# Sixteen more expert rows in each front, experts chosen one unit ahead, and VectorE adding every second V row there

### Which function is being tuned?

```python
def one_block(xb):                      # 128 tokens
    q = (xb @ wq).reshape(n, 8, 2, 64)
    s = jnp.einsum('nhpk,pmk->nhpm', q, sub_keys)
    sv, si = lax.top_k(s, 16)
    cand_s = sv[:, :, 0, :, None] + sv[:, :, 1, None, :]       # 256 candidates
    cand_i = si[:, :, 0, :, None] * 128 + si[:, :, 1, None, :]
    top_s, top_j = lax.top_k(cand_s, 16)
    e = jnp.take_along_axis(cand_i, top_j, axis=-1)            # 16 experts per head
    g = jax.nn.softmax(top_s, axis=-1)
    act = jax.nn.gelu(jnp.einsum('nd,nhkd->nhk', xb, u[e]))
    return jnp.einsum('nhk,nhkd->nd', g * act, v[e])           # u, v: (16384, 1024)
```

### What does the change do?

The constants of the plan give the first front of each layer 16 more rows (0 to 108 in place of 0 to 92, and 664 to 750 in place of 664 to 734); middle and back keep their number of rows and start 16 rows later, so that 16 rows fewer stand by themselves ahead of row 640 and at the end. For the odd rows of 0 to 89 and of 642 to 731 ScalarE makes no diagonal and TensorE no matmul: VectorE multiplies the gathered V row by the weight and adds it into `block_sum` in SBUF; at the end of these two blocks VectorE adds the PSUM sum to it, in place of ScalarE's copy. The semaphore of the V rows becomes two. The experts are chosen one unit ahead in place of two, with two steps behind each row in place of one; ahead of the first row one unit is chosen in place of two.

```diff
@@ -48,6 +48,16 @@
 ALL_ROWS = UNITS * TOPK
 U_RING, V_RING, DIAGS = 4, 4, 7
 V_LAG, DIAG_LAG = 20, 18
+
+SHARED_ROWS = ((0, 90), (642, 732))
+
+
+def added_by_dve(row):
+    return row % 2 == 1 and any(a <= row < e for a, e in SHARED_ROWS)
+
+
+def shared_block(n):
+    return any(a // BLOCK_ROWS == n for a, e in SHARED_ROWS)
 
 
 def near(n):
@@ -356,7 +366,7 @@
 
 def first_units(queries):
 
-    return queries[:1] + [("top", 0)] + queries[1:2] + [("top", 1)] + queries[2:3] + [("score", 2)] + queries[3:]
+    return queries[:1] + [("top", 0)] + queries[1:5] + [("ge", 0)] + queries[5:] + [("score", 1)]
 
 
 def whole_order():
@@ -366,19 +376,19 @@
     plan += [square] + modulation(0, 0, 4) + [turn] + heads_of_prompt(0)
     plan += blend(prompt_attention(0), modulation(0, 4, 12) + norm1(0, GROUP[1]))
     plan += [("lcv", 0)] + end[:-PH] + first_units(end[-PH:])
-    plan += weave(0, 92, heads_of(0, GROUP[1]) + first_sample_block(0))
-    plan += weave(92, 218, sample_middle(0))
-    plan += weave(218, 340, sample_back(0))
+    plan += weave(0, 108, heads_of(0, GROUP[1]) + first_sample_block(0))
+    plan += weave(108, 234, sample_middle(0))
+    plan += weave(234, 356, sample_back(0))
     plan += [("lv", 1), ("vec", 1), ("lg", 1), ("lc", 1), ("lgb", 1, 0)]
-    plan += weave(340, 408, modulation(1, 0, 10))
-    plan += weave(408, 592, norm1(1, (0, 1, 2)) + heads_of(1, (0, 1, 2)) + pooling_of(1, 0) + prompt_attention(1)
+    plan += weave(356, 424, modulation(1, 0, 10))
+    plan += weave(424, 608, norm1(1, (0, 1, 2)) + heads_of(1, (0, 1, 2)) + pooling_of(1, 0) + prompt_attention(1)
                   + tail(1, 0) + [("lcv", 1)])
-    plan += row_steps(592, 640 + 24) + [("lgb", 1, 1)]
-    plan += weave(664, 640 + 94, modulation(1, 10, 12) + norm1(1, (3, 4)) + heads_of(1, (3, 4))
+    plan += row_steps(608, 640 + 24) + [("lgb", 1, 1)]
+    plan += weave(664, 640 + 110, modulation(1, 10, 12) + norm1(1, (3, 4)) + heads_of(1, (3, 4))
                   + first_sample_block(1))
-    plan += weave(734, 858, sample_middle(1))
-    plan += weave(858, 980, sample_back(1))
-    plan += row_steps(980, ALL_ROWS + V_LAG + 2)
+    plan += weave(750, 874, sample_middle(1))
+    plan += weave(874, 996, sample_back(1))
+    plan += row_steps(996, ALL_ROWS + V_LAG + 2)
     return plan
 
 
@@ -431,8 +441,8 @@
     if kind == "fin":
         l, b = divmod(step[1], NB)
         return [(("g", 1, l, b, j), 1, step) for j in range(2)]
-    if kind == "row" and step[1] % TOPK == TOPK - 1 and step[1] // TOPK + 3 < UNITS:
-        return [(("score", step[1] // TOPK + 3), 1, ("row", step[1] + 1))]
+    if kind == "row" and step[1] % TOPK == TOPK - 1 and step[1] // TOPK + 2 < UNITS:
+        return [(("score", step[1] // TOPK + 2), 1, ("row", step[1] + 1))]
     if kind == "top":
         return [(("score", step[1]), 1, step)]
     if kind == "score":
@@ -728,7 +738,10 @@
         x_updated = Steps(sem("x_updated"), of_kind("o", "fin"))
         sum_gated = sem("peer_sum_gated")
         u_in, v_in = family("u_row_in", U_RING), family("v_row_in", V_RING)
-        u_done, v_done, tokens_ready = sem("u_rows_done"), sem("v_rows_done"), sem("tokens_ready")
+        u_done, tokens_ready = sem("u_rows_done"), sem("tokens_ready")
+        pe_rows = [r for r in range(ALL_ROWS) if not added_by_dve(r)]
+        summed = Steps(sem("v_rows_summed"), pe_rows)
+        added = Steps(sem("v_rows_added"), [r for r in range(ALL_ROWS) if added_by_dve(r)])
         idx_ready, gelu_ready, weights_ready = sem("experts_ready"), sem("gelu_ready"), sem("expert_weights_ready")
         gates_ready, diag_ready, sum_copied = sem("gates_staged"), sem("diagonals_ready"), sem("peer_sum_copied")
         top_ready, gexp_ready = sem("top_ready"), sem("gate_exp_ready")
@@ -737,7 +750,7 @@
         def position(key):
 
             unit = key[1]
-            return when[("row", (unit - 3) * TOPK + TOPK - 1)] if unit > 2 else -1
+            return when[("row", (unit - 2) * TOPK + TOPK - 1)] if unit > 1 else -1
 
         def chunk_in(ch):
             return weights_in[chunk_no[ch] % SLOTS], 16 * (chunk_no[ch] // SLOTS + 1)
@@ -764,6 +777,16 @@
             if item[3] == HEADS - 1:
                 return banks.filled(("pv", *item[:3]))
             return attended.done(item)
+
+        def v_done(row):
+
+            return added.done(row) if added_by_dve(row) else summed.done(row)
+
+        def all_v_done(row):
+
+            last_pe = max(r for r in pe_rows if r <= row)
+            theirs = [r for r in added.no if r <= row]
+            return [summed.done(last_pe)] + ([added.done(theirs[-1])] if theirs else [])
 
         block = ctx.enter_context(nc.Block())
 
@@ -980,11 +1003,9 @@
             def rope_keys_of(l, b):
                 rope(("ukv", l, b))
 
-            def gather(table, ring, row_in, row_done, row):
+            def gather(table, ring, row_in, row):
 
                 n = len(ring)
-                if row >= n:
-                    pool.wait_ge(row_done, row - n + 1)
                 col = row // TOPK % 4 * TOPK + row % TOPK
                 g.indirect_dma_start(ring[row % n], None, table,
                                      bass.IndirectOffsetOnAxis(ap=idx_st[:, col:col + 1], axis=0),
@@ -993,7 +1014,9 @@
             def row_u(row):
                 if row % TOPK == 0:
                     pool.wait_ge(idx_ready, row // TOPK + 1)
-                gather(peer_u, u_ring, u_in, u_done, row)
+                if row >= U_RING:
+                    pool.wait_ge(u_done, row - U_RING + 1)
+                gather(peer_u, u_ring, u_in, row)
 
             def expert_row(r):
                 if r == 0:
@@ -1001,7 +1024,9 @@
                         row_u(row)
                 v = r - V_LAG + V_RING
                 if 0 <= v < ALL_ROWS:
-                    gather(peer_v, v_ring, v_in, v_done, v)
+                    if v >= V_RING:
+                        pool.wait_ge(*v_done(v - V_RING))
+                    gather(peer_v, v_ring, v_in, v)
                 if r + U_RING < ALL_ROWS:
                     row_u(r + U_RING)
 
@@ -1255,11 +1280,12 @@
 
             def diagonal(row):
                 unit, k = divmod(row, TOPK)
-                if k == 0:
+                if k < 2:
                     sc.wait_ge(weights_ready, unit + 1)
-                if row >= DIAGS:
-                    sc.wait_ge(v_done, row - DIAGS + 1)
-                col, at = unit % 2 * TOPK + k, row % DIAGS
+                no = summed.at(row) - 1
+                if no >= DIAGS:
+                    sc.wait_ge(*summed.done(pe_rows[no - DIAGS]))
+                col, at = unit % 2 * TOPK + k, no % DIAGS
                 a_.activation(diags[:, at * P:(at + 1) * P], ident[:, :], ACT.Copy,
                               scale=wgt[:, col:col + 1]).then_inc(diag_ready, 1)
 
@@ -1267,22 +1293,24 @@
                 unit, k = divmod(r, TOPK)
                 if k == 0 and 1 <= unit <= UNITS:
                     gelu(unit - 1)
-                if 0 <= r - DIAG_LAG < ALL_ROWS:
+                if 0 <= r - DIAG_LAG < ALL_ROWS and not added_by_dve(r - DIAG_LAG):
                     diagonal(r - DIAG_LAG)
-                if k == 10 and unit + 2 < UNITS:
-                    gate_exp(unit + 2)
+                if k == 5 and unit + 1 < UNITS:
+                    gate_exp(unit + 1)
                 past = r - V_LAG
                 if past >= 0 and past % BLOCK_ROWS == BLOCK_ROWS - 1:
                     n = past // BLOCK_ROWS
+                    if shared_block(n):
+                        return
                     if n:
                         sc.wait_ge(*x_updated.done(("fin", n - 1)))
-                    sc.wait_ge(v_done, past + 1)
+                    sc.wait_ge(*summed.done(past))
                     a_.activation(block_sum[:, :], acc[:, :], ACT.Copy).then_inc(sum_copied, 1)
 
             does = {"vec": vectors, "nx": norm, "nT": norm_evac, "mrow": mod_row_evac, "pr": project, "tu": turn,
                     "ct": cached_turn, "cq": latent_queries, "up": queries_up, "uT": queries_turn,
                     "ck": latent_keys, "kp": values, "kv": key_squares, "kT": keys_turn, "pd": pooled,
-                    "s": exponentials, "pt": turn_probs, "ot": mixed_turn, "q": queries_evac, "top": gate_exp,
+                    "s": exponentials, "pt": turn_probs, "ot": mixed_turn, "q": queries_evac, "ge": gate_exp,
                     "row": expert_row}
             for step in plan:
                 if step[0] in does:
@@ -1647,7 +1675,8 @@
                 yield
                 after_step()
                 if unit >= 4:
-                    dve.wait_ge(v_done, (unit - 3) * TOPK)
+                    for last in all_v_done((unit - 3) * TOPK - 1):
+                        dve.wait_ge(*last)
                 v_.tensor_scalar(idx_st[:, of_unit(unit)], tk["flat"], float(layer * NEXP), None,
                                  ALU.add).then_inc(idx_ready, 1)
```

(42 more changed lines are left out.)

### What did one profiled run look like?

How to read it: one execution, slowest core, us unless ns; L and a number is a source line. 1 busy time by engine, 2 the same in 40 slices (tenths; PEclk the granted TensorE clock), 3 DMA queues, 4 the chain that set the end, 5 groups by cost and what they waited for, 6 DMA issues and landing times.

```text
span 4254.4 us, 37633 instructions
## 1 busy us (share of the span) xinstructions
PE 3638.1 (86%) x10554; PEld 1694.1 (40%) x10554; DVE 2552.0 (60%) x6442; ACT 963.6 (23%) x2490; POOL 2578.3 (61%) x2833
## 2 busy tenths in 40 slices
PE   6879889989988888888887899999898887777777
PEld 2354455534434223343342355554443432222222
DVE  1165557766665446566666555677686666666663
ACT  1212223322221112122222222232231122122121
POOL 0036546666665556676667663566676677777775
PEclk9889999999999999999999999999999999999999
DMA  6467889999999999999999988999999999999998
GB/s 239 164 217 257 285 322 397 384 391 403 362 366 387 365 393 346 354 361 351 399 393 409 359 291 299 363 365 391 395 408 348 368 404 405 407 405 405 405 397 328
DMA packets 472259, 1519.95 MB, mean 357 GB/s; under 512 B 59980, under 2 KB 78704, under 8 KB 471544
## 3 DMA queue, kind: packets, MB, share of 16 engines
q0 software_dynamic: 368640, 1342.34, 81.7%
q1 hardware_dynamic: 103416, 175.21, 11.7%
HBM read 1511.70 MB, written 5.67 MB: 357 GB/s over the span
## 4 chain that ended last, share of the span: by engine, by line
PE 40%; DMA 26%; POOL 15%; issue 9%; DVE 4%; ACT 1%; SPq 0%; DVEq 0%; ACTq 0%; POOLq 0%
PE expert_sum L2021 22%; DMA expert_rows<-in_peer_v,experts 22%; POOL expert_rows L989 14%; PE work L1780 3%; DMA expert_rows<-in_peer_u,experts 3%; PE work L1972 3%; PE work L1987 2%; PE work L1754 2%; PE work L1916 2%; PE work L1943 2%; PE work L1728 1%; DVE expert_rows L1697 1%; POOL stat_rstd L936 1%; PE work L1961 1%; PE work L1872 1%
## 5 line engine op out<-in xcount | busy, mean ns | idle before, releaser
L2021 PE MATMUL expert_sum<-expert_rows,weight_diagonals 128*128 128x512 f32 x5120 | 2489.8, 617 | 431.0 <-DMA expert_rows<-in_peer_v,experts 409.4
L1697 DVE CUSTOM_DVE_ANT_0 expert_rows<-expert_rows,tokens 128x1024 f32<-128x1024 f32 x1280 | 1557.9, 1217 | 843.0 <-DMA expert_rows<-in_peer_u,experts 829.5
L989 POOL DMA_INDIRECT expert_rows<-in_peer_v,experts x1280 | 1230.6, 961 | 905.5 <-PE expert_sum L2021 687.8
L2021 PEld LDWEIGHTS expert_sum<-expert_rows,weight_diagonals 128*128 128x128 f32 x5120 | 914.0, 193 | 1667.5 <-issue 1355.9
L989 POOL DMA_INDIRECT expert_rows<-in_peer_u,experts x1280 | 1213.6, 948 | 462.6 <-issue 349.2
L1263 ACT ACTIVATE weight_diagonals<-ident,expert_weights 128x128 f32<-128x128 f32 x1280 | 450.8, 392 | 595.9 <-PE expert_sum L2021 368.1
L1780 PE MATMUL work<-weight_ring,h_or_mixed 128*128 128x384 f32 (+3 forms) x800 | 250.3, 467 | 3.9 <-DMA weight_ring<-in_w_in 2.2
L1728 PE MATMUL work<-ident,scratch 128*128 128x128 f32 (+1 forms) x782 | 130.3, 289 | 96.9 <-DVE scratch L1355 35.7
L1754 PE MATMUL work<-weight_ring,silu_cond 128*2 128x512 f32 x384 | 175.7, 612 | 17.9 <-DMA weight_ring<-in_w_mod 17.2
L1780 PEld LDWEIGHTS work<-weight_ring,h_or_mixed 128*128 128x128 f32 x800 | 145.9, 193 | 109.7 <-issue 53.8
L933 POOL TENSOR_SCALAR stat_biased<-stat_sums 128x6 f32<-128x6 f32 (+1 forms) x82 | 17.3, 211 | 271.7 <-DVE stat_sums L1376 106.6
(11 more groups left out here) (173 smaller groups left out, 2468.4 us busy)
## 6 DMA issues: line engine op xcount, KB each, us to landing
weight_ring<-in_w_mod SPq DMA_DIRECT2D x24, 2048.0 KB, 10.7
weight_ring<-in_w_out SPq DMA_DIRECT2D x16, 2048.0 KB, 18.6
weight_ring<-in_peer_wq SPq DMA_DIRECT2D x16, 2048.0 KB, 9.6
expert_rows<-in_peer_u,experts POOLq DMA_INDIRECT x1280, 7.3
expert_rows<-in_peer_v,experts POOLq DMA_INDIRECT x1280, 7.3
weight_ring<-in_w_in SPq DMA_DIRECT2D x12, 1536.0 KB, 8.2
weight_ring<-in_w_in SPq DMA_DIRECT2D x4, 2048.0 KB, 14.1
weight_ring<-in_t_pool SPq DMA_DIRECT2D x4, 2048.0 KB, 10.3
```

Source lines behind the costliest of these rows:

```text
L989: g.indirect_dma_start(ring[row % n], None, table, bass.IndirectOffsetOnAxis(ap=idx_st[:, col:col + 1], axis=0),).then_inc(row_in[row % n] ...
L1697: v_.tensor_tensor_reduce(out=u_ring[r % U_RING], in0=u_ring[r % U_RING], in1=tokens[:, :], scale=1.0, scalar=0.0, op0=ALU.mult, op1=ALU.a ...
L2021: ins = t_.matmul(acc[:, hf * 512:(hf + 1) * 512], diags[:, at * P:(at + 1) * P], v_ring[row % V_RING][:, hf * 512:(hf + 1) * 512], start= ...
```

### How fast was the old version?

| | |
|---|---|
| median of 3 runs | 4252.23 us (4252.15 to 4257.1) |
| the profiled execution, its own time | 4256.16 us |
| its span | 4254.4 us |
| TensorE matmuls busy | 3638.1 us (86%) |
| VectorE busy | 2552.0 us (60%) |
| ScalarE busy | 963.6 us (23%) |
| GpSimd busy | 2578.3 us (61%) |
| moved by DMA | 1519.95 MB, mean 357 GB/s |
| of it by the gathers (software queue) | 1342.34 MB, 81.7% of the engines' span |

### What was expected?

It took TensorE to bound the fronts and full DMA engines the final pure row stretch; 84, 20 and 8 us off, 15 and 20 back, net 77 us off, gave 4175 us, between 4115 and 4240.

### Faster or slower?

Change in run time: +0.27%.

The changed kernel took 4270.57 us (median of 39 runs, 4255.22 to 4285.43), the kernel before in the same series 4259.04 us (39 runs, 4251.25 to 4274.74). The ratio is 1.0027, 95% interval 1.002 to 1.0034: some 11 us slower, where 77 us faster was forecast. The profiled execution after has a span of 4271.9 us.

A forecast was written before the change was run, and what follows sets the result against it.

The forecast's parts named there:

- up to the first row: Ahead of the first row: one choice of experts less, about 8 us off.
- That TensorE sets the fronts' pace: In the two fronts TensorE, not the transfers, sets the pace: busy 131 of 150 us and 180 of 200.
- The forecast's own sum: In each front TensorE does some 28 rows less than before, about 54 us of work.
- That VectorE had room for the additions: In each front VectorE takes 45 additions, 55 us, and 16 products, 20 us, and stays just below full.
- That VectorE might hold the V buffers: Slower case: VectorE, behind the mixer's waits, holds V buffers and stretches each front by 50 us; slower had chance 0.12.
- The 4300 us given for this case: Slower case's time: 50 us a front, bunched choices 0.3 us a row over 1000 rows, less part of the gain.
- The 84 us for rows moved out of the stretches where rows stand alone: 16 rows leave the pure stretch twice, at 2.63 us each: 84 us off.
- fronts 10 us shorter: The fronts get no longer, perhaps 10 us shorter each: 20 us off.
- The price of choosing experts at two steps a row, 15 us: Two steps a row bunch VectorE's work; it fits, but with four buffers some stalls appear: 15 us.
- The 20 us for weight loads on fuller queues: Rows moved into the fronts meet weight loads on fuller queues: 20 us back.

### Why the prediction of 77 us faster was wrong

The main cause: the additions cost VectorE's own time in stretches where rows and mixer steps already stand behind each other in its queue, and the relief that they give TensorE is worth less. With 88 of the 90 rows added by nobody the kernel took 0.990 of the time before, 42 us less; with them added it took 1.0027, 11 us more. These 54 us are the larger part of the 88 between forecast and result. The other 34 are missing even where nobody does the additions: the relief of TensorE then won only 31 us.

A front is a stretch in which the mixer's steps for the first sample block are woven between the rows. Where the time went is seen from when VectorE starts the first row's U product, those of rows 92 and 734, the first ones behind the two fronts (108 and 750 after), and that of row 664, where the second front starts. In us, from one profiled execution each (they are 17 us apart, the medians 11):

| stretch | forecast | before | after | change |
|---|---|---|---|---|
| up to the first row | -8 | 264.3 | 248.5 | -16 |
| the two fronts | -20, and 20 back for weight loads | 373 + 316 | 422 + 362 | +95 |
| all behind the fronts | -84, and 15 back for the choice | 1748 + 1553 | 1720 + 1520 | -62 |
| sum | -77 | 4254 | 4272 | +17 |

In the kernel with the 16 rows and without the additions the fronts lasted 409 and 350 us, 70 us more than before. The forecast took it that the additions would bring that to nothing and below; they put 25 us on top.

By single steps from the kernel before, each from a pair of kernels that differ in that step, each ratio known to between 0.07 and 0.25% on either side, so a step to between 7 and 10 us:

| step | in per cent | us |
|---|---|---|
| 16 more rows in each front and the choice one ahead, no additions | -0.28 | -12 |
| VectorE's 90 additions, TensorE still summing all rows | +0.83 | +35 |
| TensorE relieved of 90 rows, their V buffers free at the landing | -0.59 | -25 |
| these buffers held until the addition | +0.31 | +13 |
| the changed kernel | +0.27 | +11 |

The last two steps belong together: that a buffer is free at the landing is possible only because the additions in that kernel read another tile, which leaves these rows out of the output. How the holding by VectorE compares with TensorE's, as before, no pair shows.

**That TensorE sets the fronts' pace** held only in part. It was busy 131 of 150 us there, with the DMA engines at 0.83. But with 88 rows added by nobody, some 175 us of matmuls less, the kernel won only 31 us over the one that summed them on TensorE (ratios 0.990 and 0.9972), and part of that can come from buffers free earlier. From 250 to 640 us its matmuls were busy 314 us in place of 350, at a granted clock of 0.90 in place of 0.96: what is taken away comes back as idle time and as slower matmuls. In the changed kernel, at 617 us, a V row's four matmuls behind an idle gap took 3.75 us at a granted clock of 0.50, and at 629 us, behind sixteen mixer matmuls, 1.88 us at 1.00: the lower and the upper of the two levels, 1.2 and 2.4 GHz. The Trainium skill ("TensorE: Matmul & The Clock Gate", "Part 1: The HAM clock gate") says that the array falls to half its clock when it idles and returns to full when busy; this pair of times agrees. The Trainium skill's page "Perfetto Trace Analysis" ("Identifying the Most-Contended Engine") says that matmul busy time is not a good measure of how close a kernel is to the roofline; no run here measures that distance, but a busy share of 0.87 did not tell what relief was worth either. (The forecast's own sum was slightly off: 45 rows less 16 are 29, and 56 us of work, where 28 and 54 were taken.)

**That VectorE had room for the additions**, so that each front would end 10 us shorter, is the step that failed. The count was right (88 of 1.28 us; 1.22 had been taken). The forecast called VectorE "just below full", but its own figures, 75 us more over a front of some 380, make 110 of 150 us, and 106 were measured. That the rest was free to use was the error. From another tile, so that no V buffer hangs on them, the same additions cost 35 us with TensorE loaded and 41 us with it relieved, a third of their 113 us of busy time. VectorE's average share hides that it waits for the mixer's steps on other engines (7.44 us for one output product), and that U products, which free the gathers' buffers, and mixer steps, for which TensorE waits, queue up behind whatever it does. Both waits grew when the additions came in with TensorE still summing all rows: TensorE's for VectorE's mixer steps from 44 to 57 us over the two fronts, GpSimd's for U products from 18.8 to 23.5 us from 250 to 640 us. How much of the 35 us either carries was not tested apart.

**That VectorE might hold the V buffers** was named as the way to a slower kernel, at 50 us a front. The mechanism is there (52.7 us of waits for it from 250 to 640 us, one of 11.24 us, which held up GpSimd's part of a norm and left TensorE idle for 11.06 us, where it was idle for 5.45 before), at a far smaller price: 13 us in all over the same additions without that tie. The 4300 us given for this case do not follow from its terms: 0.3 us a row over 1000 rows is 300 us, so with 50 a front, and even all 112 us of gain taken off, the time would be 288 us above the kernel before, and not 48.

**The 84 us for rows moved out of the stretches where rows stand alone, with fronts 10 us shorter.** A row costs 2.63 us there, and 1.94 us of TensorE in a front. Without the additions the 16 rows made the fronts 36 and 34 us longer, a little more than 16 times 1.94, which is 31. Against the 42 us each saves behind its front that is a gain of 14 us. The first U product ran 16 us earlier and not 8, which makes 30; with the 22 us taken off that two steps of the choice behind each row cost by themselves, 8 are left, near the measured 12. In the changed kernel the fronts got 49 and 46 us longer: the shortening never came.

**The price of choosing experts at two steps a row, 15 us.** Two steps behind each row, alone, cost 22 us (ratio 1.0051, 1.0034 to 1.0069), with the choice still two units ahead. The average had room (1.6 of 2.63 us a row), and still it cost. Which wait carries it stays open: the rate fell by about 1% in long stretches with no wait of its own in the lists. With the choice one ahead the price was not tried apart, but looks the same: without the additions the stretches behind the fronts got 64 us shorter, where 84 had been forecast.

**The 20 us for weight loads on fuller queues** had no row behind them, and no run shows them: from 250 to 640 us the waits of TensorE's matmuls hold none for a weight, before or after. The 5 and 3 us by which the 16 rows made the fronts longer than their matmuls are all that is left for such a term.

**The additions without the rest** took 1.0003 of the time before (0.9988 to 1.0018): with fronts of 92 and 70 rows they are neutral, and on the denser fronts they cost 0.55% net. That VectorE was fuller there (246.58 in place of 225.53 us of 390, before any addition) fits, and was not tested apart.

### What carries over to other kernels?

Price work that is moved to an in-order engine by what else stands in that engine's queue, not by its busy share: here a third of the added busy time became time of the kernel although the engine was only 71% busy with it (106 of 150 us). Price the relief of the busiest engine just as carefully, with a run that simply leaves the work out; it bounds what moving it in this way can win (31 us here for 175 us of matmuls, buffers free earlier included). And when more work is to overlap with a stretch, its gain is the cost outside less the cost inside.

### What did the runs show of the hardware?

The relief of TensorE lowered its granted clock in every kernel that had it, whatever VectorE did: 0.90 with the additions alone, 0.90 with the rows left out, 0.87 in the changed kernel and with the additions from another tile, against 0.96 to 0.97 in the four kernels whose TensorE summed all rows (250 to 640 us). A V row in the front (400 to 550 us) cost TensorE 2.30 us in the changed kernel in place of 1.94, so part of what is moved away is paid back on what stays: of 175 us of matmuls taken off, the busy time over the whole span shows 107.
